# Gate product and bonus sum of the head pairs on 64x64 tiles, in a two-layer encoder trunk

## The chip, the cores and the metric

The kernel runs on one core of one Trainium2 chip. The metric is the device time of one execution in microseconds; a change is read from the medians of runs of both kernels on the same chip. Everything is fp32.

## What is computed

Two layers of a bidirectional encoder trunk over 256 tokens of width 1024: a SwiGLU feed-forward, a mixer of three branches, and a second feed-forward, each with norms and modulation. The change lies in one branch of the mixer, the RWKV-7 time mixing with 16 heads of 64. For it the reference computes, cut to what matters:

```python
gate = jax.nn.sigmoid(cg) @ g2                     # cg: (256, 160), g2: (160, 1024)
...
y = y_fwd + y_bwd                                  # two scans with a delta-rule state
yn = ((y - mu) * lax.rsqrt(var + RWKV_GN_EPS)).reshape(bsz, s, RWKV_DIM) * ln_w + ln_b
bonus = jnp.sum(rh * heads(k_dir[:, :, 0] + k_dir[:, :, 1]) * r_k, axis=-1, keepdims=True) * vh
out = (yn + bonus.reshape(bsz, s, RWKV_DIM)) * gate
```

## The kernel before

The kernel is written engine by engine, with every instruction's order fixed by hand and semaphores between the engines; an engine that waits lets nothing behind the wait pass. The 16 heads are worked on as 8 pairs (p = 0 to 7), two heads on the 128 partitions. Channels lie on partitions and the 256 tokens along the row, in CH = 4 chunks of L = 64. On the tensor engine (PE) one function, `pair_body`, issues a pair:

- the fill point "ops", then a wait for the pair's operands (`ops_ready`, DVE), then `pair_turn_y(p - 1)`, which turns the normalised y of the pair before (bank 0, left half);
- for each direction d the products of the chunk operands: 64x64 tiles, moving 192 or 64 columns, into banks 2 to 5. For d = 1 they wait until DVE and ACT have read those of d = 0; between the two lies the fill point "mid";
- the levels k0 to k4 of an inverse by halves, PE and DVE in turns (banks 2 to 5);
- the state steps j = 0 to 3: products into banks 4 (r), 5 (u), 0 (state) and 6 (y), each evacuated by DVE. At j = 0 also `pair_lora(p + 1)`, at j = 2 `pair_gate(p + 1)`, and after j = 3 `pair_bonus(p + 1)`, which turns the values of the next pair, issues the fill point "end", waits for DVE's product `bprod` and sums it over each head with a block matrix of ones, 128x128, into the right half of bank 0.

The fill products (`fill(p, point)`) are steps of another large projection, 64x64 tiles with 256 moving columns into banks 1 and 7, a fixed number of steps at each named point (`FILL_PAIR`).

The gate of a pair is a product over 160 rows: 128 of them in `lora[:, 2]` and 32 in `g2b`, both accumulated in the left half of bank 2. ACT evacuates it when `gate_done` is up, and evacuates fill items ahead of and behind that in its own fixed order. On POOL `next_pair` waits for `gate_done` before it loads the weights of the pair after (four DMAs), and then computes the power of the group norm.

On DVE, at the start of a pair: the norm of the pair before; a copy of the turned values, which waits for `bonus_done` (line 2616); `pair_ops`, four tensor products; `pair_scale(p - 1)`, which raises `yx_ready` (what the turn waits for); in pairs 2 to 7 two steps of a convolution (`convolve(2)`); `pair_finish(p - 1)`, three operations that wait for the turn; the product of the bonus with the values, which raises `bonus_evac`; and then the evacuations of the d = 0 products.

Each fp32 product is issued as two instructions, so counts in the profile are twice those of `mm` in the code. All calls of `mm` have the line 1039, those of the helpers `tt`, `ts` and `stt` on DVE lines 2228, 2231 and 2234.

Of the kernel before, what the change touches and what calls it, by code (L numbers as in the profile page):

```python
# [16 lines left out]
ALU = mybir.AluOpType  # L17
# [4 lines left out]
P = 128  # L22
D = 1024
KT = D // P
S = 256
# [13 lines left out]
L = 64  # L39
# [175 lines left out]
def build(nc, a, out):  # L215
    with ExitStack() as ctx:
# [19 lines left out]
        onesblk = sb("onesblk", [P, 2, L])  # L236
# [49 lines left out]
        cg = carve([S])  # L286
# [750 lines left out]
        def _(pe):  # L1037
            def mm(o, lhsT, rhs, start=True, stop=True):
                return pe.matmul(o, lhsT, rhs, start=start, stop=stop)  # L1039
# [209 lines left out]
            for l in range(DEPTH):  # L1249
# [142 lines left out]
                def pair_gate(q):  # L1392

                    pe.wait_ge(*lora_evac(l, q + 1))
                    mm(ps[:, 2, 0:S], lora[:, 2, :], cg[:, :], True, False)
                    mm(ps[:, 2, 0:S], g2b[:, :], cg2[:, :], False, True).then_inc(gate_done.sem, 1)

                def pair_bonus(q):

                    for c in range(CH):  # L1400
                        by_other_head(ps[:, 0, c * L:(c + 1) * L], rkv[:, 16 + q, c * L:(c + 1) * L], stack_i[:, :], to_other=True)
                    if q:
                        fill(q - 1, "end")
                    else:
                        fill(-1, "rates0")
                        fill(-1, "rates1")
                    pe.wait_ge(*decay_ready(l, q + 1))
                    mm(ps[:, 0, S:2 * S], onesblk[:, :, :].rearrange("p a b -> p (a b)"), bprod[:, :]).then_inc(bonus_done.sem, 1)

                def pair_turn_y(q):  # L1410

# [5 lines left out]
                def pair_body(p, first, last):  # L1417
# [8 lines left out]
                    for d in range(2):  # L1426
                        u = 2 * p + d
                        if d:
                            fill(p, "mid")
                            pe.wait_ge(*btm_evac(l, u))  # L1430
                            pe.wait_ge(*m2_evac(l, u))
                        for c in range(CH):
                            bank, at = 2 + c // 2, (c % 2) * 3 * L
                            moving = ar[:, d, c, :, :].rearrange("p u t -> p (u t)")
                            by_head(ps[:, bank, at:at + 3 * L], bdec[:, d, c, :], moving)
                            by_other_head(ps[:, 2 + bank, at:at + 3 * L], kdec[:, d, c, :], moving, to_other=True)
                            at = 6 * L + (c % 2) * L
                            ins = by_head(ps[:, bank, at:at + L], ar[:, d, c, 0, :], bdec[:, d, c, :])
                            keys = by_other_head(ps[:, 2 + bank, at:at + L], bdec[:, d, c, :], ar[:, d, c, 0, :], to_other=True)
                        ins.then_inc(m1_done.sem, 1)  # L1440
                        keys.then_inc(m2_done.sem, 1)
# [40 lines left out]
                    for j in range(CH):  # L1482
                        if j:
                            fill(p, f"s{j}")
                            pe.wait_ge(*s_evac(l, 3 * p + j))
                            for d in range(2):
                                c = chunk(d, j)
                                ins = by_other_head(ps[:, 4, d * L:(d + 1) * L], ar[:, d, c, 0, :], st8[:, j, d, :], False, d == 1,
                                                    to_other=True)
                            ins.then_inc(r_done.sem, 1)  # L1490
                            for d in range(2):
                                c = chunk(d, j)
                                by_head(ps[:, 6, c * L:(c + 1) * L], ar[:, d, c, 1, :], st8[:, j, d, :], False, False)
                                if j < CH - 1:
                                    state_share(j, d)
                        else:
                            for d in range(2):
                                for c in range(CH):
                                    values_share(ps[:, 6, c * L:(c + 1) * L], mk[:, d, c, L:2 * L], c, d == 0 and c == 0, False)
                            for d in range(2):  # L1500
                                state_share(j, d)
                        fill(p, f"r{j}")
                        if j == 0:
                            pe.wait_ge(*dd_ready(l, (p + 1) * 2 * LV))
                        pe.wait_ge(*r_evac(l, 4 * p + j + 1))
                        for d in range(2):
                            if d and j < CH - 1:
                                c = chunk(d, j + 1)
                                by_head(ps[:, 4, d * L:(d + 1) * L], mk[:, d, c, 0:L], vtm[:, c, :], d == 0, False)
                            ins = by_other_head(ps[:, 5, d * L:(d + 1) * L], dd[:, d, 1, chunk(d, j), :], rs[:, d, :])  # L1510
                            if d == 0 and j < CH - 1:
                                c = chunk(d, j + 1)
                                by_head(ps[:, 4, d * L:(d + 1) * L], mk[:, d, c, 0:L], vtm[:, c, :], d == 0, False)
                        ins.then_inc(u_done.sem, 1)
                        fill(p, f"u{j}")
                        pe.wait_ge(*u_evac(l, 4 * p + j + 1))
                        if j < CH - 1:
                            for d in range(2):
                                ins = by_head(ps[:, 0, d * L:(d + 1) * L], btm[:, d, chunk(d, j), :], us[:, j, d, :], False, d == 1)
                            ins.then_inc(s_done.sem, 1)  # L1520
                        for d in range(2):
                            c = chunk(d, j)
                            ins = by_head(ps[:, 6, c * L:(c + 1) * L], mb[:, d, c, L:2 * L], us[:, j, d, :], False,
                                          j == CH - 1 and d == 1)
                        if j == CH - 1:
                            ins.then_inc(y_done.sem, 1)
                        if j == 0 and not last:
                            pair_lora(p + 1)
                        if j == 2 and not last:
                            pair_gate(p + 1)  # L1530
                    if not last:
                        pair_bonus(p + 1)

# [690 lines left out]
        def _(dve):  # L2224
            own = Serial(dve, dve_own, settled)

            def tt(o, i0, i1, op):
                return dve.tensor_tensor(o, i0, i1, op)  # L2228
# [11 lines left out]
            def raised(ins, pair):  # L2240
                own.raise_(ins, *pair)
# [210 lines left out]
            for l in range(DEPTH):  # L2452
# [158 lines left out]
                def pair_body(p, first, last):  # L2611
# [7 lines left out]
                    if not first:  # L2619
                        pair_scale(p - 1)  # L2620
                        if p in CONV_AT_LEVELS:
                            convolve(2)
                        pair_finish(p - 1)
                    raised(tt(bonus, ps[:, 0, S:2 * S], rkv[:, 16 + p, :], ALU.mult),
                           bonus_evac(l, p + 1))
                    b4, b44 = [P, CH, L], [P, 2, 2, L]
                    for d in range(2):
# [401 lines left out]
```

## Time and profile before

| | |
|---|---|
| median of 3 runs | 2737.57 us (2735.68 to 2737.82) |
| profiled execution | 2737.22 us |
| its span | 2735.5 us, 66483 instructions |
| PE, matmuls | 2620.0 us busy (96%), 30077 instructions |
| DVE | 1413.6 us busy (52%), 2560 |
| ACT | 499.4 us busy (18%), 1016 |
| POOL | 232.0 us busy (8%), 372 |
| chain that ended last | PE 81%, DVE 11%, ACT 3%, issue 2%, DMA 2%, POOL 1% |

A matmul is busy from its start to the end of its results, so several are in flight at once and a busy PE need not be a full one. PEld is the load of the stationary operand, which overlaps with matmuls. "Issue" is time in which an engine waited for nothing that the profile shows. The granted clock of PE (PEclk) is a share of 2.4 GHz: 1.00, or 0.50, which is 1.2 GHz.

### The profile page before, as it was taken

What the parts mean: (1) busy time and instruction counts of PE and PEld (TensorE: products, weight loads), DVE (VectorE), ACT (ScalarE), POOL (GpSimd) and SP (SyncE); (2) the same over time, 40 slices, a digit from 0 to 9 for tenths busy, and PEclk for the clock granted to TensorE, in tenths of its full rate; (3) what the DMA queues carried; (4) which work ended last, traced back from release to release, by engine and by line L of the source; (5) the groups of instructions that cost most, each with busy time, mean ns of one, the idle gap of its engine ahead of it and who ended that gap; (6) DMA issues with size and microseconds to landing.
All of it is one profiled execution on the core that took longest, in us unless ns stands there. A gap on an engine that the chain in (4) does not pass through costs nothing.

```text
span 2735.5 us, 66483 instructions
## 1 busy us (share of the span) xinstructions
PE 2620.0 (96%) x30077; PEld 1906.3 (70%) x30077; DVE 1413.6 (52%) x2560; ACT 499.4 (18%) x1016; POOL 232.0 (8%) x372
## 2 busy tenths in 40 slices
PE   6999999999999999999999999999999899999999
PEld 6777877777775555577787778777778745546776
DVE  3552465677775856312035425456787768562001
ACT  1000223122222332100010011322222223221000
POOL 6000102000001101100000010110000011100000
PEclk9999999999999999999999999999999999999999
DMA  9894433322327542484469734423222275424452
GB/s 364 309 337 151 133 117 123 111 83 92 116 80 239 169 168 94 144 291 165 157 242 340 271 128 142 152 91 113 87 83 88 91 253 191 143 96 154 138 168 93
DMA packets 226348, 445.12 MB, mean 163 GB/s; under 512 B 7545, under 2 KB 102327, under 8 KB 226065
## 3 DMA queue, kind: packets, MB, share of 16 engines
q1 hardware_dynamic: 211376, 395.59, 41.5%
q0 software_dynamic: 12960, 38.98, 4.5%
q8 instruction: 236, 3.87, 0.6%
q10 hardware_dynamic: 1728, 6.29, 0.6%
q14 instruction: 48, 0.39, 0.0%
HBM read 422.88 MB, written 17.96 MB: 161 GB/s over the span
## 4 chain that ended last, share of the span: by engine, by line
PE 81%; DVE 11%; ACT 3%; issue 2%; DMA 2%; POOL 1%; DVEq 0%; ACTq 0%; SPq 0%; POOLq 0%
PE ps L1039 79%; DVE scratch L2228 5%; DVE scratch L2231 2%; DVE scratch L2234 1%; DVE gbc L2234 1%; PE ps L1068 1%; DVE scratch L2544 1%; DMA scratch<-in_ada_w 1%; DMA ring<-in_w_in 1%; DMA scratch<-acs_scratch 0%; DMA acs_scratch<-scratch 0%; ACT scratch L2053 0%; ACT scratch L2051 0%; ACT scratch L2200 0%; DVE x L2234 0%
## 5 line engine op out<-in xcount | busy, mean ns | idle before, releaser
L1039 PE MATMUL ps<-hT,ring 64*64 64x256 f32 (+3 forms) x9472 | 1147.9, 367 | 8.3 <-issue 3.1
L1039 PEld LDWEIGHTS ps<-hT,ring 64*64 64x64 f32 (+2 forms) x9472 | 943.0, 160 | 155.9 <-issue 35.8
L1039 PE MATMUL ps<-scratch 64*64 64x32 f32 (+6 forms) x15264 | 846.7, 255 | 56.8 <-DVE scratch L2228 16.1
L1039 PEld LDWEIGHTS ps<-scratch 64*64 64x64 f32 (+2 forms) x15264 | 592.6, 140 | 332.3 <-issue 206.2
L2228 DVE TENSOR_TENSOR scratch<-scratch,ps 128x256 f32<-128x256 f32 (+3 forms) x314 | 155.2, 494 | 661.1 <-ACT scratch L1895 533.1
L1039 PE MATMUL ps<-ring,hT 64*64 64x256 f32 (+2 forms) x2816 | 425.4, 421 | 5.3 <-DVE scratch L2234 2.6
L1039 PEld LDWEIGHTS ps<-ring,hT 64*64 64x64 f32 (+1 forms) x2816 | 228.7, 149 | 143.3 <-issue 116.8
L2228 DVE TENSOR_TENSOR scratch<-scratch 128x512 f32<-128x512 f32 (+4 forms) x426 | 276.1, 648 | 75.4 <-ACTq L2035 31.8
L1039 PE MATMUL ps<-ring,scratch 128*128 128x512 f32 x512 | 234.7, 593 | 0.5
L2234 DVE SCALAR_TENSOR_TENSOR scratch<-scratch,ccol 128x1024 f32<-128x1024 f32 x120 | 154.2, 1285 | 15.2 <-DMA scratch<-in_ada_w 11.3
L1895 ACT ACTIVATE scratch<-ps 128x512 f32<-128x512 f32 x40 | 23.9, 597 | 746.1 <-PE ps L1039 746.1
L1039 PEld LDWEIGHTS ps<-ring,scratch 128*128 128x128 f32 x512 | 92.3, 190 | 88.8 <-issue 87.9
L2228 DVE TENSOR_TENSOR scratch<-ps,lvl 128x128 f32<-128x128 f32 (+1 forms) x224 | 73.9, 330 | 70.5 <-PE ps L1039 68.2
L2231 DVE TENSOR_SCALAR scratch<-scratch 128x64 f32<-128x64 f32 (+6 forms) x256 | 85.7, 335 | 40.6 <-ACTq L2202 15.4
L2234 DVE SCALAR_TENSOR_TENSOR scratch<-ps,der,scratch 128x255 f32<-128x255 f32 (+1 forms) x112 | 54.0, 482 | 92.2 <-ACTq L1920 88.7
L837 POOL TENSOR_TENSOR stat<-stat,mhalf 128x1 f32<-128x1 f32 x24 | 14.6, 609 | 994.2 <-DVE stat L2231 994.2
L1990 ACT ACTIVATE scratch<-ps 128x512 f32<-128x512 f32 x48 | 26.5, 595 | 257.6 <-PE ps L1039 257.6
L1918 ACT ACTIVATE scratch<-ps,der 128x256 f32<-128x256 f32 (+1 forms) x56 | 26.6, 474 | 146.3 <-PE ps L1039 145.0
L2228 DVE TENSOR_TENSOR scratch<-ps,gbc 128x512 f32<-128x512 f32 x24 | 16.6, 692 | 58.4 <-ACTq L1821 57.7
L930 POOL TENSOR_TENSOR scratch<-scratch 128x1024 f32<-128x1024 f32 x8 | 19.8, 2471 | 305.9 <-ACT scratch L1957 305.9
L2228 DVE TENSOR_TENSOR scratch<-ps,rmask 128x512 f32<-128x512 f32 x64 | 44.3, 691 | 2.2
L2234 DVE SCALAR_TENSOR_TENSOR scratch<-scratch,prm 128x254 f32<-128x254 f32 (+2 forms) x80 | 38.7, 484 | 2.8
(228 smaller groups left out, 1392.8 us busy)
## 6 DMA issues: line engine op xcount, KB each, us to landing
ring<-in_w_in SPq DMA_DIRECT2D x56, 2048.0 KB, 9.0
ring<-in_ffn_w SPq DMA_DIRECT2D x88, 1024.0 KB, 9.0
scratch<-in_ada_w SPq DMA_DIRECT2D x35, 2048.0 KB, 16.2
scratch<-in_ffn_w SPq DMA_DIRECT2D x44, 1024.0 KB, 5.0
ring<-in_w_branch_mamba SPq DMA_DIRECT2D x8, 2048.0 KB, 8.0
scratch<-acs_scratch POOLq DMA_DIRECT2D x24, 512.0 KB, 5.8
scratch<-fill_scratch SPq DMA_DIRECT2D x16, 512.0 KB, 8.7
ring<-in_w_branch_rwkv SPq DMA_DIRECT2D x4, 2048.0 KB, 11.1
```

The lines of the kernel that those rows point to most:

```text
L837: pool.tensor_tensor(stat[:, to + t:to + t + 1], stat[:, mean + t:mean + t + 1], mhalf[:, 0:1], ALU.pow).then_inc(rstd_ready.sem, 1)
L930: pool.tensor_tensor(v, v, zsig, ALU.mult).then_inc(silu_product.sem, 1)
L1039: return pe.matmul(o, lhsT, rhs, start=start, stop=stop)
L1068: ins = pe.transpose(ps[:, 4 + 2 * t + kt // 4, (kt % 4) * P:(kt % 4 + 1) * P], of[:, t, kt * P:(kt + 1) * P], ident[:, :])
L1895: act.activation(sgm[:, j % 2, :], ps[:, 2 * (g % 2), :], ACT.Sigmoid).then_inc(ffn_sig.sem, 1)
L1918: own.step(act.activation(dst, ps[0:cols, 2 * pair + m // 2, (m % 2) * S:(m % 2 + 1) * S], ACT.Identity, scale=der[0:cols, ds(mcol, 1)]))
L1990: act.activation(dst, ps[:, FILL_BANKS[r], :], ACT.Identity).then_inc(fill_evac.sem, 1)
L2228: return dve.tensor_tensor(o, i0, i1, op)
L2231: return dve.tensor_scalar(o, i0, s1, s2, op0, op1)
L2234: return dve.scalar_tensor_tensor(out=o, in0=i0, scalar=s, in1=i1, op0=op0, op1=op1)
L2544: own.step(dve.tensor_tensor_scan(gi.rearrange(f512), reset[:, :, :].rearrange("p a b -> p (a b)"), lwb.rearrange(f512), 0.0, ALU.mult, AL ...
```

## The change

The gate product is done in two halves. At j = 2 the first half: rows 0 to 63 of `lora` as two 64x64 tiles, and `g2b` as two tiles of 32 rows and 64 columns. At j = 3, after the step's last product, the second half: rows 64 to 127 of `lora` as two 64x64 tiles, which raises `gate_done`. The bonus sum of pairs 1 to 7 becomes two 64x64 products, one for each head, into the right half of bank 5 in place of bank 0; pair 0 keeps its old form, and its gate too. As bank 5 is also written by the products of d = 0, these now wait for `bonus_evac`.

```diff
+                def pair_gate_first(q):
+
+                    pe.wait_ge(*lora_evac(l, q + 1))
+                    for w, low in ((lora[0:64, 2, :], cg[0:64, :]), (g2b[:, :], cg2[:, :])):
+                        for c in range(2):
+                            cols = slice(64 * c, 64 * c + 64)
+                            mm(ps[cols, 2, 0:S], w[:, cols], low, low.shape[0] == 64, False)
+
+                def pair_gate_second(q):
+
+                    for c in range(2):
+                        cols = slice(64 * c, 64 * c + 64)
+                        ins = mm(ps[cols, 2, 0:S], lora[64:P, 2, cols], cg[64:P, :], False, True)
+                    ins.then_inc(gate_done.sem, 1)
...
                     pe.wait_ge(*decay_ready(l, q + 1))
-                    mm(ps[:, 0, S:2 * S], onesblk[:, :, :].rearrange("p a b -> p (a b)"), bprod[:, :]).then_inc(bonus_done.sem, 1)
+                    if q:
+                        for h in range(2):
+                            hh = slice(L * h, L * h + L)
+                            ins = mm(ps[hh, 5, S:2 * S], onesblk[hh, h, :], bprod[hh, :])
+                    else:
+                        ins = mm(ps[:, 0, S:2 * S], onesblk[:, :, :].rearrange("p a b -> p (a b)"), bprod[:, :])
+                    ins.then_inc(bonus_done.sem, 1)
...
                             fill(p, "mid")
                             pe.wait_ge(*btm_evac(l, u))
                             pe.wait_ge(*m2_evac(l, u))
+                        else:
+                            pe.wait_ge(*bonus_evac(l, p + 1))
...
                         if j == 2 and not last:
-                            pair_gate(p + 1)
+                            pair_gate_first(p + 1)
+                        if j == 3 and not last:
+                            pair_gate_second(p + 1)
...
-                    raised(tt(bonus, ps[:, 0, S:2 * S], rkv[:, 16 + p, :], ALU.mult),
+                    raised(tt(bonus, ps[:, 5 if p else 0, S:2 * S], rkv[:, 16 + p, :], ALU.mult),
                            bonus_evac(l, p + 1))
```

## Rows read from the trace of the kernel before

**Rows 1.** The page, part 1: busy time, share of the span, instructions.
```profile
PE 2620.0 (96%) x30077; PEld 1906.3 (70%) x30077; DVE 1413.6 (52%) x2560; ACT 499.4 (18%) x1016; POOL 232.0 (8%) x372
```

**Rows 2.** Windows, layer 0: length, PE, PEld, DVE, ACT, POOL busy, PEclk, DMA share, GB/s.
```profile
418.00:850.00 432.00, 400.90 (x10472) 326.56 (x10472) 304.96 (x697) 95.64 (x179) 37.70 (x50) 0.99 0.31 103
```

**Rows 3.** Timeline (start, us, what, count), step 2 to 3: loads, then DVE.
```profile
734.43 0.30 PEld L1039 LDWEIGHTS ps<-scratch 128*128 128x128 f32 x2
...
735.06 0.29 PEld L1039 LDWEIGHTS ps<-scratch 32*128 32x128 f32 x2 [0.33 <-issue]
735.69 0.15 PEld L1039 LDWEIGHTS ps<-scratch 64*64 64x64 f32 x3 [0.33 <-issue]
...
734.72 0.54 DVE L2231 TENSOR_SCALAR scratch<-scratch 128x64 f32<-128x64 f32 x2
```

**Rows 4.** Groups by form, 589.8 to 593.2, PE: busy us, mean ns.
```profile
L1039 PE MATMUL ps<-hT,ring 64*64 64x256 f32 x64 | 3.7, 376 | 0.0
```

**Rows 5.** Timeline of PE around the bonus sum of pair 3.
```profile
580.16 0.83 PE L1039 MATMUL ps<-hT,ring 64*64 64x256 f32 x12
580.92 0.70 PE L1039 MATMUL ps<-scratch,onesblk 128*128 128x256 f32 x2
581.55 0.66 PE L1039 MATMUL ps<-hT,ring 64*64 64x256 f32 x8
```

**Rows 6.** Timeline of pair 3, from the norm's power to the d = 1 weights.
```profile
582.72 1.03 POOL L915 TENSOR_TENSOR scratch<-scratch,mhalf 128x4 f32<-128x4 f32 x1 [3.42 <-DVE scratch L2231]
...
587.65 0.57 PE L1039 MATMUL ps<-stack_i,scratch 64*64 64x64 f32 x14
...
588.01 0.38 PE L1039 MATMUL ps<-scratch 64*64 64x192 f32 x2
...
588.41 0.54 DVE L2231 TENSOR_SCALAR scratch<-ps,prm 128x256 f32<-128x256 f32 x1 [0.91 <-PE ps L1039]
...
589.91 0.42 DVE L2228 TENSOR_TENSOR scratch<-ps,scratch 128x256 f32<-128x256 f32 x1
...
590.36 0.42 DVE L2228 TENSOR_TENSOR scratch<-ps,lvl 128x256 f32<-128x256 f32 x1
...
596.25 0.42 DVE L2228 TENSOR_TENSOR scratch<-ps,lvl 128x256 f32<-128x256 f32 x1 [0.75 <-PE ps L1039]
```

**Rows 7.** Timeline: PE resumes after a copy by DVE.
```profile
565.60 0.29 DVE L2678 COPY scratch<-ps 128x128 f32<-128x128 f32 x1
...
565.95 1.95 PE L1039 MATMUL ps<-scratch 64*64 64x64 f32 x51 [1.68 <-DVE scratch L2678]
```

**Rows 8.** Timeline of pair 0: bonus product, d = 0 products, their first evacuation.
```profile
426.29 0.42 DVE L2228 TENSOR_TENSOR scratch<-ps,scratch 128x256 f32<-128x256 f32 x1
...
426.36 1.99 PE L1039 MATMUL ps<-scratch 64*64 64x192 f32 x64 [0.91 <-issue]
...
428.45 0.42 DVE L2228 TENSOR_TENSOR scratch<-ps,lvl 128x256 f32<-128x256 f32 x1 [1.73 <-PE ps L1039]
```

**Rows 9.** Timeline of DVE in pair 4, ahead of the d = 1 evacuation.
```profile
651.38 0.42 DVE L2228 TENSOR_TENSOR scratch<-ps,lvl 128x256 f32<-128x256 f32 x1 [0.16 <-PE ps L1039]
```

**Rows 10.** Timeline of pair 6: first d = 0 product, bonus product.
```profile
747.66 0.37 PE L1039 MATMUL ps<-scratch 64*64 64x192 f32 x1
...
749.56 0.42 DVE L2228 TENSOR_TENSOR scratch<-ps,scratch 128x256 f32<-128x256 f32 x1
```

**Rows 11.** Idle times of PE, windows behind them, groups by form in the first.
```profile
714.09 1.18 PE L1039 MATMUL ps<-scratch 64*64 64x32 f32 x34 [2.41 <-issue]
...
1858.82 0.28 PE L1039 MATMUL ps<-scratch 64*64 64x64 f32 x3 [2.36 <-issue]
...
714.00:717.40 3.40, 3.31 (x71) 3.32 (x75) 1.15 (x4) 0.00 (x0) 0.00 (x0) 0.50 0.10 37
...
1858.80:1862.20 3.40, 3.34 (x82) 2.81 (x86) 2.15 (x4) 0.00 (x0) 0.00 (x0) 1.00 0.02 5
...
L1039 PE MATMUL ps<-hT,ring 64*64 64x256 f32 x10 | 1.8, 648 | 0.0
```

## The prediction

> **What bounds the kernel now.** I read the busy table of the page first: TensorE (PE) has work in flight for 96% of the span [rows 1]. So look next for how tightly the pair stage, the only one that the change touches, is filled: one stretch per layer, by windows; in that of layer 0 (432 us) PE is busy 400.9 us and VectorE (DVE) 305.0, and the other is like it [rows 2]. PE there runs two things in one fixed order of instructions: the steps of the pair, which wait for DVE and back, and pieces of the fill products between them, a written number at each point. Since the amount of fill at each point is fixed, an idle microsecond of PE is not filled by anything else, and whoever is later at a point sets the time. So the third view is the timeline of the places where the edits lie.
>
> **The gate product, before.** In the timeline of step 2 to step 3 of one pair [rows 3] the weights of the 128x128 product load at 734.43, those of the 32x128 product at 735.06 and the next 64x64 weights at 735.69, with 0.33 us of idle loader between. Each product is issued as two streams of 256 columns. What a stream takes can be read from the fill: 64 streams of 256 columns on 64x64 tiles keep PE busy for 3.7 us, the last of them 376 ns in flight [rows 4], so 3.3 / 63 = 0.053 each, and as four tiles run side by side, 0.21 us for one. From load to load 1.26 us pass for 4 streams, 0.85 us: each change of form costs (1.26 - 0.85) / 2 = 0.2 us. With the third change, into the first form, the gate takes about 1.4 us of PE. DVE had released step 3 at 734.72 + 0.54 = 735.26 [rows 3], so 0.3 to 0.4 us of it stood on the chain.
>
> **The gate product, after.** First half: two products on rows 0 to 63 (two streams, 0.43 us, the two column tiles beside each other), then g2b's, which has only 32 rows, another 0.43 us. The question is whether 32x64 among 64x64 is a change of form too. The row that is nearest is 128x128 to 32x128, where it cost 0.2 us [rows 3]; I take that it changes twice here (0.15 to 0.2 each). Then the first half takes about 1.15 us in place of 1.4: gain 0.25. The other end: no change of form, 0.85 us, and the gain is capped by DVE's release, at 0.37. The Trainium skill, "TensorEngine Tiling (Array Packing)", Key Properties, says that changing the tiling mode, not just the tile, drains TensorE; it lists 32-row and 64-row tiles as different modes, which the 0.33 us of idle loader ahead of the 32x128 weights agrees with. By it the gain is the 0.25, without it the 0.37. Second half: 2 products on rows 64 to 127 after step 3, 0.43 us where nothing runs beside it, 0.21 us where the other two tiles are used meanwhile by the turning of the values that follows. So the gate as a whole costs PE 1.06 to 1.6 us against 1.4.
>
> **What the later gate_done does to queues.** It comes some 2.8 us later. On ACT the evacuation of the gate is behind it, and behind that the evacuations that belong to "end"; only in pair 4 does a fill item end at "u3", so there the next item can start up to 0.8 us later, twice in all, at most 1.6 us. On POOL next_pair waits for it: four DMA issues of 0.55 us and then the group norm's power, which starts at 582.72 in an ordinary pair [rows 6]; the issues ended about 3.4 us before that and would now end about 0.6 us before. The weights themselves are needed a pair later, about 45 us. I cost both at nothing; if POOL were late, DVE has 3.3 us of ops between.
>
> **The bonus product.** Before: the last fill product starts at 580.16 + 0.83 - 0.38 = 580.61, the first after it at 581.55 plus 0.05 (0.43 in flight in place of 0.38) [rows 5]; of the 0.99 us between, 0.21 would pass anyway, so the bonus costs 0.78 us: 0.43 of streams and two changes of form. After, for q >= 1: the two diagonal tiles, each 0.43 us, no change of form: 0.21 us where the fill products that follow use the other two tiles, 0.43 where they don't. Gain 0.35 to 0.57 us, less the second gate half, 0.21 to 0.43.
>
> **Gain per pair.** 0.25 + 0.35 - 0.43 = 0.17 at least where the tiles don't overlap (0.05 with some loss at the edges), 0.37 + 0.57 - 0.21 = 0.73 at most. I take 0.33, since DVE, not PE, sets the start of the values' copy in most pairs, and it gains from the first term alone. 14 pairs: 4.6 us (0.7 to 10).
>
> **The new wait.** Bank 5 is written by the d = 0 products of the same pair, so PE now waits for bonus_evac before the first of them. What is ahead of that on DVE? See the ordinary pair [rows 6]: PE turns y at 587.65 and starts the d = 0 products right behind, at 588.01; DVE finishes the pair before from 588.41 on and multiplies the bonus at 589.91, ending 590.33, all behind that turn. Before, these 2 us of DVE lay beside the 1.8 us of the d = 0 products (64 streams in 1.99 us, the last still in flight at the end [rows 8]). Now they are in sequence. PE resumes about 0.1 us after DVE's release, as at 565.89 to 565.95 and the slightly longer first product [rows 7]. So PE waits 590.33 + 0.1 - 588.01 = 2.42 us. Behind the wait on PE are the d = 0 products, the "mid" fill and the d = 1 products: nothing moves ahead of it. DVE for its part goes on at 590.36 with the d = 0 weights; now these come 2.09 us after the first product (426.36 to 428.45 in the first pair, where DVE was waiting [rows 8]), so at 590.43 + 2.09 = 592.5, 2.16 us later.
>
> In pairs 1 to 3 PE leads: DVE waits 0.75 us for the d = 1 products [rows 6]. They pay the whole 2.42. In pairs 4 to 7 DVE is nearly level (0.16 us of wait in pair 4 [rows 9]), so they pay 2.16 to 2.42; I take 2.2. Where DVE itself is late at the turn the wait is no shorter: in pair 6 the products start at 747.66 and the bonus ends at 749.56 + 0.42 = 749.98, 2.42 with the resumption [rows 10]. In pair 0 there is no y to finish; the bonus is 0.42 us right after ops: 426.71 + 0.1 - 426.36 = 0.45. Sum: 6 x 2.42 + 8 x 2.2 + 2 x 0.45 = 33.0 us. After the d = 1 products come the levels, a strict exchange of PE and DVE, which absorbs nothing; the longer idle times later in a pair (1.68 us at 564.27) end with an ACT chain that itself starts from a fill item of this pair, so they move along.
>
> **The clock.** Each pair gets a new PE idle time of about 2.2 us. Idle times of that size occur before: after 2.41 us the granted clock is 0.50 (its 1.2 GHz level) for 3.4 us and more, after 2.36 us it is 1.00 [rows 11], and of that second kind there are three in the pair stages (2.22 to 2.36 us). At 0.50 a 64x256 stream has 648 ns in flight [rows 11] against 376 at full clock [rows 4]. So 1 in 4 of the like idle times was followed by the low level; it costs half of 3.4 us, 1.7, where PE sets the pace, twice that if it lasts twice as long. Expected of 14: 3.5 times, 6 us; none at least, 7 times 2 us at most.
>
> **Sum.** The profiled execution took 2737.22 us, span 2735.5, in line with the median 2737.57. 2737.2 + 33.0 - 4.6 + 6 = 2771.6 us; I forecast 2771. Bounds: 2737.2 + 33.0 - 10 = 2760 with the largest gains and no fall of the clock; 2737.2 + 33.0 - 0.7 + 14 + 1.6 = 2785.
>
> **The rivals.**
> 1. *The wait costs as above, and the clock never falls for it* (three of four like idle times kept it): 2737.2 + 33 - 4.6 = 2765.6, between 2760 and 2769. Chance 0.30. My forecast, with falls in some pairs (2769 to 2785): 0.48.
> 2. *Part of the wait is absorbed later in the pair*, by the 1.2 to 2.4 us idle times that each pair has after its levels, if what they wait for is not moved along (a weight load, the queue's own feeding: the 2.41 us are named "issue"). If it swallows 1 us in 14 pairs: 2752 to 2757. Against: the chain before them starts from fill work of the pair. Chance 0.12.
> 3. *The other side: no slower.* The place is the four full-width products. If all of their 1.4 + 0.78 = 2.18 us vanished, because the tiled streams run wholly beside other tiles' work, 14 pairs gain 30.5 us against 33.0: 2739.7, no change that can be told (0.2% is 5.5 us, about what a measurement of this kernel can tell from none). It decides from a gain of 2 us in a pair on. Against: the first gate half alone has two streams one after the other on the same tiles, and DVE's release caps its gain at 0.37. Chance 0.06 for within 0.2%, 0.03 for faster.
> 4. *The edit doesn't wait as it reads*, because bonus_evac is already up: excluded in all but pair 0 by the order on DVE, where the finishing of the pair before needs the turn that PE issues just ahead of the wait. It and anything else that I have not named: 0.01, counted as slower.
>
> Slower is 0.48 + 0.30 + 0.12 + 0.01 = 0.91; same 0.06; faster 0.03. The range that holds 8 in 10 is 2756 to 2785.
>
> **What would show it.** PE's wait ahead of the first 64x192 products of each pair, ended by DVE's tensor product, near 2.2 us, 14 times, and about 0.45 twice; on DVE an idle of about 2.1 us after the bonus, which ends with PE; the gate's first half with 32x64 weights and an idle of the loader around them (else they are no change of form); fill products straight behind the bonus; stretches at 0.50 behind some of the new idle times. Wrong would be: DVE's release ahead of PE's arrival, pairs that are not 1.7 to 2.3 us longer, or a clock that falls in most pairs.

## The result, and the profile after

| | median us (runs) | ratio to before, 95% interval |
|---|---|---|
| before, beside it | 2737.07 (2735.68 to 2737.82; 4) | |
| after | 2780.2 (2774.59 to 2782.7; 4) | 1.0155 (1.0141 to 1.017) |

The change makes the kernel slower by 43 us, 1.6%. The forecast was 2771 and the range 2756 to 2785. The profiled execution took 2780.07 us, its span is 2778.3 us, and the mean granted clock over it is 0.986, where it was 0.993 before.

The page, part 1 (busy time, share of the span, instructions), to be laid beside [rows 1]:

```profile
PE 2633.5 (95%) x30217; PEld 1920.2 (69%) x30217; DVE 1411.2 (51%) x2560; ACT 498.7 (18%) x1016; POOL 231.3 (8%) x372
```

PE has 140 instructions more and 13.5 us more of busy time in a span that is 42.8 us longer. So most of the loss is not work but idle time, and busy time has grown although no large product was added: a first sign of slower streams. The pair stage of layer 0, by windows, to be laid beside [rows 2]:

```profile
424.00:874.00 450.00, 401.41 (x10497) 330.55 (x10490) 298.06 (x683) 92.64 (x175) 37.23 (x50) 0.96 0.28 95
```

It is 18 us longer with the same 401 us of PE. The granted clock in it has gone from 0.99 to 0.96. The waits of PE (total us, times, longest), before and then after, name the idle time:

```profile
PE ps L1039 <- DVE scratch L2228: 22.5, 68, 3.2
```

```profile
PE ps L1039 <- DVE scratch L2253: 53.3, 82, 3.2
```

Line 2253 is the same helper as 2228, moved down by the diff. The row has 14 waits more and 30.8 us, and is made up of two changes: 14 waits of 2.08 to 2.11 us and the two of pair 0 (1.40 us each) are new, together 32.2 us, and two of 0.8 us are gone, which stood ahead of the d = 1 products of pair 1. The timeline of pair 3 (start, us, engine, what, count; in brackets the idle time before and what ended it), to be laid beside [rows 6]:

```profile
597.84 0.63 PE L1039 MATMUL ps<-stack_i,scratch 64*64 64x64 f32 x16
598.60 0.54 DVE L2256 TENSOR_SCALAR scratch<-ps,prm 128x256 f32<-128x256 f32 x1 [0.86 <-PE ps L1039]
599.18 0.88 DVE L2253 TENSOR_TENSOR scratch<-scratch 128x256 f32<-128x256 f32 x2
600.10 0.42 DVE L2253 TENSOR_TENSOR scratch<-ps,scratch 128x256 f32<-128x256 f32 x1
600.58 2.00 PE L1039 MATMUL ps<-scratch 64*64 64x192 f32 x64 [2.10 <-DVE scratch L2253]
602.67 0.42 DVE L2253 TENSOR_TENSOR scratch<-ps,lvl 128x256 f32<-128x256 f32 x1 [2.15 <-PE ps L1039]
```

The turn of y, three finishing operations and the bonus product (600.10) are now one chain, at the end of which PE resumes, 0.06 us after DVE's 600.52. DVE then idles for 2.15 us while the d = 0 products run. From the start of the turn to the first d = 0 product it is 600.58 - 597.84 = 2.74 us, where it was 588.01 - 587.65 = 0.36 [rows 6]: the products are 2.38 us late. The row's 2.10 us are the idle part of that, counted from the end of the last turn product in flight. The wait stands where the prediction put it, on both engines, and with the 2.2 to 2.42 us of the working. In pair 0, which has no y to finish, PE's idle time went only from 0.91 us [rows 8] to 1.40:

```profile
427.63 1.99 PE L1039 MATMUL ps<-scratch 64*64 64x192 f32 x64 [1.40 <-DVE scratch L2253]
```

In pair 4 the same wait of 2.10 us has another end. The 64 products behind it last 3.50 us and not 2.00:

```profile
657.95 3.50 PE L1039 MATMUL ps<-scratch 64*64 64x192 f32 x64 [2.10 <-DVE scratch L2253]
```

Windows behind the wait (columns as in [rows 2]), pair 4 and then pair 3:

```profile
658.20:661.60 3.40, 3.40 (x68) 2.90 (x64) 0.07 (x1) 0.08 (x1) 0.00 (x0) 0.50 0.99 314
...
600.60:604.00 3.40, 3.40 (x96) 2.89 (x100) 1.26 (x3) 0.53 (x2) 0.00 (x0) 1.00 0.98 303
```

Groups by form in the first of these (busy us, mean ns of one; idle before it):

```profile
L1039 PE MATMUL ps<-scratch 64*64 64x192 f32 x32 | 3.3, 499 | 2.1 <-DVE scratch L2253 2.1
```

At 0.50, the 1.2 GHz level, PE issues 68 products in these 3.4 us against 96, and one is in flight for 499 ns. Six of the 14 waits of 2.10 us are followed by such a fall (pairs 1, 2, 4 and 6 of layer 0, 4 and 7 of layer 1). Added up over the two pair stages, the clock is low for 54.6 us, against 23.9 before. Of the 30.7 us more, 20.5 are the six stretches of 3.4 us behind these waits; the rest lies elsewhere in the pairs.

The gate's first half in the timeline of the loader, and DVE's release of step 3, to be laid beside [rows 3]:

```profile
642.38 0.65 PEld L1039 LDWEIGHTS ps<-scratch 64*64 64x64 f32 x20 [0.38 <-DVE scratch L2703]
...
643.27 0.54 DVE L2256 TENSOR_SCALAR scratch<-scratch 128x64 f32<-128x64 f32 x2
...
643.42 0.19 PEld L1039 LDWEIGHTS ps<-scratch 32*64 32x64 f32 x4 [0.39 <-issue]
...
644.00 0.34 PEld L1039 LDWEIGHTS ps<-scratch 64*64 64x64 f32 x16 [0.38 <-DVE scratch L2256]
```

The loader idles for 0.39 us ahead of the 32x64 weights, as it did for 0.33 ahead of the 32x128 weights before: 32x64 among 64x64 is a change of form, as the prediction took it to be. That agrees with the rule of the Trainium skill that it weighed ("TensorEngine Tiling (Array Packing)", Key Properties). The 0.38 us behind them are less clear, since step 3 also waits for DVE: DVE releases it at 643.27 + 0.54 = 643.81, 0.20 us into that idle time, and the loader resumes 0.19 us later. Before, it resumed 0.43 us after the release (735.26 and 735.69 [rows 3]), so step 3 now follows DVE 0.24 us sooner, and so it is within 0.01 us in all 14 pairs. The bonus sum, to be laid beside [rows 5]:

```profile
648.08 1.02 PE L1039 MATMUL ps<-hT,ring 64*64 64x256 f32 x13
648.74 0.38 PE L1039 MATMUL ps<-scratch,onesblk 64*64 64x256 f32 x2
648.75 0.57 PE L1039 MATMUL ps<-hT,ring 64*64 64x256 f32 x2
648.95 0.38 PE L1039 MATMUL ps<-scratch,onesblk 64*64 64x256 f32 x2
649.02 0.81 PE L1039 MATMUL ps<-hT,ring 64*64 64x256 f32 x9
```

Fill products start 0.01 us after the first pair of bonus streams and 0.07 us after the second (648.75, 649.02), and not after their ends; by the code they have the two tiles that the bonus leaves free. The tiles do what they were said to.

### The profile page after: what moved, and what is told of

It is laid out like the page before. It is cut to its first block, busy times and chain, and to the rows that moved or that the text cites. A ratio compares the mean times of both kernels' runs of the same rounds, so it can differ in the third digit from the quotient of the medians.

```text
span 2778.3 us, 66765 instructions
## 1 busy us (share of the span) xinstructions
PE 2633.5 (95%) x30217; PEld 1920.2 (69%) x30217; DVE 1411.2 (51%) x2560; ACT 498.7 (18%) x1016; POOL 231.3 (8%) x372
## 4 chain that ended last, share of the span: by engine, by line
PE 81%; DVE 12%; ACT 3%; issue 2%; DMA 1%; POOL 1%; DVEq 0%; ACTq 0%; SPq 0%; POOLq 0%
PE ps L1039 79%; DVE scratch L2253 5%; DVE scratch L2256 2%; DVE scratch L2259 1%; DVE gbc L2259 1%; PE ps L1068 1%; DVE scratch L2569 1%; DMA scratch<-in_ada_w 1%; ACT scratch L2078 0%; ACT scratch L2076 0%; DMA scratch<-acs_scratch 0%; DMA acs_scratch<-scratch 0%; ACT scratch L2225 0%; DVE x L2259 0%; POOL scratch L998 0%
## 5 line engine op out<-in xcount | busy, mean ns | idle before, releaser
L1039 PE MATMUL ps<-scratch 64*64 64x32 f32 (+8 forms) x15376 | 857.9, 259 | 81.5 <-DVE scratch L2253 46.9
L1039 PEld LDWEIGHTS ps<-scratch 64*64 64x64 f32 (+3 forms) x15376 | 596.0, 142 | 361.0 <-issue 197.1
L1039 PE MATMUL ps<-ring,hT 64*64 64x256 f32 (+2 forms) x2816 | 431.8, 426 | 6.6 <-issue 3.7
L1039 PEld LDWEIGHTS ps<-ring,hT 64*64 64x64 f32 (+1 forms) x2816 | 235.5, 152 | 144.1 <-issue 117.1
L2259 DVE SCALAR_TENSOR_TENSOR scratch<-scratch,ccol 128x1024 f32<-128x1024 f32 x120 | 154.2, 1285 | 13.7 <-DMA scratch<-in_ada_w 9.7
L1920 ACT ACTIVATE scratch<-ps 128x512 f32<-128x512 f32 x40 | 23.9, 597 | 745.6 <-PE ps L1039 745.6
```

What stands on the lines that cost most here:

```text
L1920: act.activation(sgm[:, j % 2, :], ps[:, 2 * (g % 2), :], ACT.Sigmoid).then_inc(ffn_sig.sem, 1)
L2259: return dve.scalar_tensor_tensor(out=o, in0=i0, scalar=s, in1=i1, op0=op0, op1=op1)
```

## The experiments

The 95% intervals reach 0.0009 to 0.0022 to either side, 2.5 to 6 us. In the table and below, "excess" is (ratio - 1) x 2738 us, 2738 being the rounded median of before in these runs.

| kernel | median us (runs) | ratio, interval | excess us |
|---|---|---|---|
| after | 2780.2 (4) | 1.0155 (1.0141 to 1.017) | 42.4 |
| e3, the wait alone | 2778.29 (4) | 1.0142 (1.0127 to 1.0157) | 38.9 |
| e2, bonus sum and wait alone | 2776.24 (4) | 1.0142 (1.012 to 1.0164) | 38.9 |
| e5, after, PE kept busy in the wait | 2765.78 (4) | 1.0102 (1.0087 to 1.0117) | 27.9 |
| e7, after, wait two chunks later | 2760.2 (4) | 1.0082 (1.0064 to 1.0101) | 22.5 |
| e1, gate halves alone | 2747.1 (10) | 1.0029 (1.0014 to 1.0044) | 7.9 |
| e4, after, bonus product early | 2741.02 (10) | 1.001 (1.0 to 1.002) | 2.7 |
| e8, only the order of e4 | 2738.25 (12) | 1.0005 (0.9996 to 1.0014) | 1.4 |
| e6, e4 with the old gate | 2734.2 (12) | 0.9988 (0.9978 to 0.9997) | -3.3 |
| e10, e4, first half, late signal | 2733.8 (12) | 0.9983 (0.9972 to 0.9994) | -4.7 |
| e9, e4, first half, early signal | 2729.59 (6) | 0.9968 (0.9956 to 0.998) | -8.8 |

What the clock takes can be estimated for every run from its mean granted clock, which is recorded to 0.001 (2.7 us). (1 - clock) x span is what the low level costs if PE sets the pace all the while, so it is an upper bound. Its means are 36.8 us for after, 36.1 for e2, 31.2 for e3, 28.3 for e7, 25.3 for e1, 22.5 for e4, 22.3 for e10, 19.6 for e6 and e8, 19.4 for e5, 16.8 for e9, and 19.6 to 20.6 for before beside the experiments, with standard errors of 0.7 to 3.3 us.

**e3: the wait alone, in the kernel before.**

```diff
                             pe.wait_ge(*m2_evac(l, u))
+                        else:
+                            pe.wait_ge(*bonus_evac(l, p + 1))
```

> The kernel before with nothing but the new wait: PE waits for bonus_evac ahead of the d = 0 products, gate and bonus sum in their old form and bank. Theory: 14 waits of about 2.1 us idle (2.2 to 2.4 us of delay) and two of 0.45 us, 33 us, and some falls of the clock to 0.50 behind them, 5 to 12 us: 2773 to 2784, as slow as the changed kernel or slower by the few us which the tiles save. Rival (the wait is partly absorbed by later idle times, and the tiled forms themselves cost the rest): 2752 to 2765.

Measured 38.9 us more than before. The row of its waits is that of after, 82 times:

```profile
PE ps L1039 <- DVE scratch L2230: 53.6, 82, 3.2
```

With no product changed, the wait alone brings 38.9 of the 42.4 us; the difference of 3.5 us lies inside the intervals. So the tiles did not win back the 4.6 us of the working.

**e1: the gate in halves alone.** After, with the bonus sum as before and no wait (cut from the difference to after).

```diff
-                    if q:
-                        for h in range(2):
...
-                        else:
-                            pe.wait_ge(*bonus_evac(l, p + 1))
```

> The kernel before with the gate in two halves alone: the bonus sum keeps its 128x128 form and bank 0, and there is no new wait. Theory (the new wait and the falls of the clock behind it make the whole loss; the gate's halves are a small gain): step 3 starts about 0.4 us earlier and the second half costs 0.2 to 0.4 us where the values are turned, so 1 to 8 us faster than before, about 2732. Rival (the halves cost what they save, since the 32-row part still changes the form twice): within 2 us of before. Second rival (the later gate_done delays POOL or ACT): slower than before by 3 us or more.

Measured 7.9 us slower than before, with the interval clear of 1, 0.56 us in each of 14 pairs. The expectation had a gain of 1 to 8 us; the prediction's own terms for the gate, 0.25 to 0.37 less 0.21 to 0.43, run from a loss of 0.18 to a gain of 0.16 in a pair. By the estimate above up to 25.3 - 19.6 = 5.7 of the 7.9 us are clock.

**e5: after, PE kept busy during the wait.** Twenty products of the matrix of ones, on data that nothing depends on, go ahead of the wait in pairs 1 to 7; the step d = 0 overwrites what they leave.

```diff
                         else:
+                            if p:
+                                for _ in range(5):
+                                    for r in range(2):
+                                        for c in range(2):
+                                            rr, cc = slice(64 * r, 64 * r + 64), slice(64 * c, 64 * c + 64)
+                                            mm(ps[cc, 2 if r == c else 4, 0:S], onesblk[rr, c, :], hT[rr, 0, :])
                             pe.wait_ge(*bonus_evac(l, p + 1))
```

> The changed kernel, with 20 additional 64x64 products of 256 columns (five on each of the four tiles, 2.1 us of streams) in pairs 1 to 7 ahead of the new wait, into banks which the products behind the wait overwrite; they are read by nobody. The delay by the wait stays, but PE is not idle in it. Theory (the falls of the clock cost 8 to 12 us of the loss): the granted clock stays 1.00 behind the waits and the time is 2768 to 2774. Rival (the falls are there but cost nothing, since DVE sets the pace behind them): 2778 to 2784, as the changed kernel.

Measured 27.9, so 14.5 us less than after, for more work on PE, and a little below the 2768 to 2774 us of the expectation. Its timeline in pair 4, the pair in which the clock fell after the change:

```profile
647.63 2.33 PE L1039 MATMUL ps<-hT,onesblk 64*64 64x256 f32 x38
649.41 0.42 DVE L2259 TENSOR_TENSOR scratch<-ps,scratch 128x256 f32<-128x256 f32 x1
649.89 2.00 PE L1039 MATMUL ps<-scratch 64*64 64x192 f32 x64
651.99 0.42 DVE L2259 TENSOR_TENSOR scratch<-ps,lvl 128x256 f32<-128x256 f32 x1 [2.15 <-PE ps L1039]
```

and the window behind the wait:

```profile
650.00:653.40 3.40, 3.40 (x96) 2.86 (x100) 1.34 (x3) 0.61 (x2) 0.00 (x0) 1.00 1.00 317
```

The d = 0 products start at the same point of DVE's order and DVE idles for the same 2.15 us, so the wait is still there in full; only PE isn't idle in it, and the clock stays at 1.00. In the two pair stages it is low for 27.3 us, against 54.6 after the change. Half of the difference, 13.7 us, is what streams at half the rate would cost if PE set the pace all the while, and the runs show 14.5. All runs agree with the two profiled ones: the mean granted clock is 0.985 to 0.988 in the four of after and 0.991 to 0.996 in the four of e5, by the estimate above 36.8 - 19.4 = 17.4 us at most. So this part of the loss is the clock, not the wait.

**e4: after, with the bonus product moved up on DVE.** The bonus gets two buffers in turn, and its product stands right behind the copy of the values, ahead of the operand products, the scale, the convolution and the finishing of the pair before.

```diff
+        bonuses = (bonus, merged[:, 1, 0:S])
...
                           vtm_ready(l, p + 1))
+                    raised(tt(bonuses[p % 2], ps[:, 5 if p else 0, S:2 * S], rkv[:, 16 + p, :], ALU.mult),
+                           bonus_evac(l, p + 1))
                     dve.wait_ge(*exps_ready(l, p + 1))
```

> The changed kernel, but DVE multiplies the bonus right behind the copy of the values, into one of two buffers in turn, so that bonus_evac is up long before PE asks for it. All tiles are as in the changed kernel. Theory: the 2.1 us idle times ahead of the d = 0 products are gone and with them the falls of the clock; what is left is the gain of the tiles, 0.3 to 0.7 us a pair: 2724 to 2734, faster than before. DVE's order moves the operands 0.46 us later, which the fill at ops covers. Rival (the tiled forms cost something themselves, or the operands' 0.46 us are on the chain): 2737 to 2745.

Measured 2.7: 39.7 of the 42.4 us are gone. The expectation had 2724 to 2734 us, so the gain of the tiles did not appear; 2741 lies in the range of its rival, by which the tiled forms cost something themselves (e1, e6 and e8 tell which). The timeline of its pair 3:

```profile
582.06 0.42 DVE L2642 COPY scratch<-ps 128x256 f32<-128x256 f32 x1
582.52 0.42 DVE L2254 TENSOR_TENSOR merged<-ps,scratch 128x256 f32<-128x256 f32 x1
...
586.99 0.57 PE L1040 MATMUL ps<-stack_i,scratch 64*64 64x64 f32 x14
587.35 0.38 PE L1040 MATMUL ps<-scratch 64*64 64x192 f32 x2
...
587.45 1.93 PE L1040 MATMUL ps<-scratch 64*64 64x192 f32 x62
```

The wait instruction is still in the program, but what it waits for is done at 582.94, 4.4 us ahead of PE's arrival; the d = 0 products follow the turn at once. What cost the 40 us was the place of one DVE operation of 0.42 us.

Between e5 and e4 lies the pure wait without its clock: 27.9 - 2.7 = 25.2 us, less than 14 x 2.38 = 33.3. Some 8 us of it came back, more than half of it in pair 1 of the two layers. There PE had already waited for DVE ahead of the d = 1 products. The first d = 0 and d = 1 products of pair 1 of layer 1, in e4 and then in e5:

```profile
1823.93 0.38 PE L1040 MATMUL ps<-scratch 64*64 64x192 f32 x2
...
1831.09 1.99 PE L1040 MATMUL ps<-scratch 64*64 64x192 f32 x64 [0.81 <-DVE scratch L2254]
```

```profile
1838.92 1.99 PE L1039 MATMUL ps<-scratch 64*64 64x192 f32 x64
...
1845.06 1.94 PE L1039 MATMUL ps<-scratch 64*64 64x192 f32 x64
```

From the one to the other it is 7.16 us in e4 and 6.14 in e5, and the same in layer 0: 1.0 us of the new wait takes the place of an old one, in each layer. The longest idle time after the levels of the same pair, again in e4 and then in e5:

```profile
1857.92 0.40 PE L1040 MATMUL ps<-scratch 64*64 64x64 f32 x12 [2.66 <-issue]
```

```profile
1872.51 0.56 PE L1039 MATMUL ps<-scratch 64*64 64x64 f32 x20 [1.14 <-issue]
```

Here an idle time that nothing in the profile releases is 1.5 us shorter, as rival 2 has it; this is one case, and no run shows what ends it. From copy of the values to copy of the values pair 1 of layer 0 is 1.3 us longer in e5 than in e4 and pair 1 of layer 1 1.1 us shorter, while pairs 2 to 6 of the two layers are 1.7 to 2.95 us longer in nine cases of ten and 0.3 in the tenth.

**e2: the bonus sum on tiles and the wait, the old gate.**

```diff
-                            pair_gate_first(p + 1)
-                        if j == 3 and not last:
-                            pair_gate_second(p + 1)
+                            pair_gate(p + 1)
```

> The changed kernel with the gate in its old form: bonus tiles in bank 5 and the new wait. Theory (wait 29 us, falls of the clock 10 to 14, gate halves 0 to 5): 2770 to 2778. Rival (the gate's halves save time): 2783 to 2788.

Measured 38.9, the same as e3. With the wait in place the falls of the clock scatter the runs (2769.81 to 2781.79), and this comparison can't tell a gain of a few microseconds from none. The kernels in which PE doesn't wait (e6 and e8) do it better.

**e7: after, with the wait where bank 5 is first written.** Chunks 0 and 1 of d = 0 go into other banks, so only chunks 2 and 3 need the bonus out of the way.

```diff
-                        else:
-                            pe.wait_ge(*bonus_evac(l, p + 1))
                         for c in range(CH):
+                            if d == 0 and c == 2:
+                                pe.wait_ge(*bonus_evac(l, p + 1))
```

> The changed kernel with the new wait moved behind the d = 0 products of chunks 0 and 1, which write banks 2 and 4 only, so that it stands right ahead of the first product into bank 5. Theory: 0.9 us of products lie beside the 2.1 us wait, idle 1.2 us; 12 us less of wait and most of the clock's 14 us: 2752 to 2762. Rival (the clock's share is not tied to the length of the idle time): 2765 to 2769.

Measured 22.5, 19.9 us better than after and as expected. The timeline of PE in pair 3, which shows the products in two parts:

```profile
592.51 1.05 PE L1039 MATMUL ps<-scratch 64*64 64x192 f32 x30
594.78 1.11 PE L1039 MATMUL ps<-scratch 64*64 64x192 f32 x32 [1.22 <-DVE scratch L2253]
```

The idle time is 1.22 us in place of 2.10, 14 x 0.88 = 12.3 us less. In the profiled execution none of these 14 idle times is followed by 0.50, and the clock is low for 27.3 us of the pair stages, as in e5. But that execution was the fastest of the four (2755.32 us, the others 2758.56 to 2763.01). Over all four the estimate above gives 28.3 us, between the 19.4 of e5 and the 36.8 of after: the shorter wait frees the clock in part, by some 8.5 us, and 12.3 + 8.5 = 20.8 agrees with the 19.9.

**e6 and e8: the early bonus product with the old gate, and with the old bonus sum too.** e6 is e4 with `pair_gate(p + 1)` at j = 2 as before. e8 also has the 128x128 bonus sum in bank 0 and no wait, so that only DVE's order differs from before. e6 against after, cut, and then e8 against before, cut:

```diff
-                            pair_gate_first(p + 1)
-                        if j == 3 and not last:
-                            pair_gate_second(p + 1)
+                            pair_gate(p + 1)
```

```diff
+                    raised(tt(bonuses[p % 2], ps[:, 0, S:2 * S], rkv[:, 16 + p, :], ALU.mult),
+                           bonus_evac(l, p + 1))
...
-                    raised(tt(bonus, ps[:, 0, S:2 * S], rkv[:, 16 + p, :], ALU.mult),
-                           bonus_evac(l, p + 1))
```

> The early bonus product with the bonus sum on 64x64 tiles in bank 5, and the gate in its old form (128x128 and 32x128, in one piece at j = 2). Theory (the second half of the gate and the evacuations behind it cost what the first half saves; the bonus tiles alone save PE 0.3 to 0.5 us a pair where PE leads at the turn): 1 to 6 us faster than before, and 3 to 8 us faster than the early bonus with the gate in halves. Rival (the bonus tiles save nothing either, as DVE sets the pace): within 2 us of before and of the early bonus with the gate in halves.

> The kernel before with DVE's early bonus product alone: gate and bonus sum in their old forms and banks, no new wait. Theory (the order on DVE is free, since the operands' 0.46 us are covered by the fill at ops): within 3 us of before; its difference to the early bonus with bonus tiles and old gate is what those tiles save. Rival (the operands come late): 4 to 8 us slower than before.

Measured -3.3 for e6 and 1.4 for e8. The order alone gives nothing (the interval holds 1). The bonus sum on tiles is worth -3.3 - 1.4 = -4.7 us, 0.34 in each of 14 pairs, and their intervals (0.9978 to 0.9997, and 0.9996 to 1.0014) overlap by a hair. Rows bear it out. The copy of the values and the first d = 0 product of pair 3, in e8 and then in e6:

```profile
583.95 0.42 DVE L2632 COPY scratch<-ps 128x256 f32<-128x256 f32 x1
...
589.30 0.38 PE L1040 MATMUL ps<-scratch 64*64 64x192 f32 x2
```

```profile
585.61 0.42 DVE L2640 COPY scratch<-ps 128x256 f32<-128x256 f32 x1
...
590.61 0.38 PE L1040 MATMUL ps<-scratch 64*64 64x192 f32 x2
```

From the one to the other it is 5.35 us in e8 and 5.00 in e6. The gain is 0.31 to 0.37 us in pairs 1 to 4 and 7 of both layers and nothing in pairs 5 and 6 (4.80 in both kernels), 3.5 us in all. The gate in halves costs 2.7 + 3.3 = 6.0 us (e4 against e6), which agrees with the 7.9 of e1; by the estimate above up to 22.5 - 19.6 = 2.9 of the 6.0 are clock. e6 is the version that computes all of the reference and is faster than both kernels, by 0.12% (0.03 to 0.22) than the one before: 2734.2 us against 2737.72 beside it.

**e9 and e10: why the gate in halves costs.** Both are e4 with the second half left out. e9 raises `gate_done` with the first half, e10 with the last turn of the values, about where the second half stood.

```diff
-                        if j == 3 and not last:
-                            pair_gate_second(p + 1)
```

> The early bonus product with bonus tiles and the first half of the gate alone: the second half (rows 64 to 127 of the gate's weights) is left out, so the gate is incomplete, and gate_done is raised by the first half at j = 2. Theory (what the gate in halves loses lies in the second half and in the later gate_done, not in the first half): 2730 to 2734, as fast as the early bonus with the old gate (2734) or 1 to 4 us faster. Rival (the 32-row tiles with their two changes of form cost it): 2738 to 2742, like the early bonus with the gate in halves (2741).

> The same with gate_done raised late, by the last product that turns the values behind j = 3, where the gate in halves would raise it or a little later; the second half is left out here too. If the late gate_done costs (ACT's evacuations in pair 4, POOL's loads): 2 to 4 us slower than with gate_done at j = 2. If the streams of the second half cost: as fast as with gate_done at j = 2, and 4 to 8 us faster than with both halves (2741).

Measured -8.8 and -4.7. From e6 to e9 the gate shrinks to its first half: 5.5 us less. From e9 to e10 only the signal moves: 4.1 us more. From e10 to e4 the streams of the second half come in: 7.4 us more. The intervals of e6, e9 and e10 overlap in part, so of these three steps only the last is beyond doubt by the medians, and the clock may have a part in the first two (16.8 us in e9, by the estimate above, against 19.6 in e6 and 22.3 in e10). Rows give part of the last one: from the copy of the values to the first d = 0 product, the same stretch as above, it is 4.80 to 5.00 us in e9 and e10 and 4.8 to 5.4 in e4, 3.6 us more over the 14 pairs. The middle one has rows of its own. At the end of pair 4 a fill product waits for ACT; before, after, e9 and e10 in turn:

```profile
684.62 1.53 PE L1039 MATMUL ps<-hT,ring 64*64 64x256 f32 x24 [0.43 <-ACT scratch L1990]
```

```profile
699.67 0.38 ACT L2098 ACTIVATE scratch<-ps 128x256 f32<-128x256 f32 x1 [2.89 <-PE ps L1039]
699.95 1.08 ACT L2015 ACTIVATE scratch<-ps 128x512 f32<-128x512 f32 x2
701.18 1.53 PE L1039 MATMUL ps<-hT,ring 64*64 64x256 f32 x24 [1.29 <-ACT scratch L2015]
```

```profile
681.63 1.09 PE L1040 MATMUL ps<-hT,ring 64*64 64x256 f32 x16 [0.43 <-ACT scratch L2015]
```

```profile
686.57 0.66 PE L1040 MATMUL ps<-hT,ring 64*64 64x256 f32 x8 [1.55 <-ACT scratch L2017]
```

Where the signal is early the idle time is 0.43 us, where it is late 1.29 to 1.55. ACT reads the gate (699.67) only when `gate_done` comes, and the evacuation that PE needs stands behind it in ACT's order. The prediction had named just this, up to 0.8 us twice, and set it to nothing; it is 0.9 to 1.1 us each time. It is there in both layers and goes with the signal alone: 1.29 us in after, e1, e4, e5 and e7, 1.55 in e10, and 0.43 in the six kernels that raise it at j = 2. That makes about 2 of the 4.1 us. The rest of that step is inside the interval.

## Why the prediction came out as it did

The total held, but in part by luck: one term was too large and the two others erred the other way. The working had 33.0 for the wait, 6 for the clock and -4.6 for the tiles: 34.4. The runs have 25.2, 14.5 and 2.7 (e4, which is the whole change without its wait): 42.4.

- **The new wait: right in place and mechanism, its sum too large.** It is there 14 times at 2.10 us and twice as a small one, PE and DVE trade the same 2 us, and e3 with the wait and nothing else shows nearly the whole loss. Its length in one pair, 2.38 us in pair 3, is that of the working (2.42). The pure loss was 25.2 us (e5 less e4), not 33.0, since some 8 us came back. The working took pair 3 for pairs 1 to 3; in pair 1 PE had a wait of 0.8 us for DVE ahead of the d = 1 products, which it did not look at, and 1.0 us of the 2.38 went into that in each layer. So rival 2 took part, mostly in pair 1; it had expected 1 us in every pair. The working had the argument that the idle times after the levels move along with the pair; for the one shown above, which the profile names "issue", it doesn't hold.
- **The clock: right in mechanism, too small by half.** One like idle time in four was followed by 0.50 in the trace of before; of the new ones it was 6 of 14 (7 of 14 in e3, 5 of 14 in e2). The cost was 14.5 us, not 6. A share that was read from four cases was too weak a base, and low stretches elsewhere in the pairs (10.2 of the 30.7 us) were not counted at all. Rival 1, the wait with the clock untouched, is what e5 builds, and it ended at 2765.8, where the rival had 2765.6; but that it met is chance, as its two terms were each off, 25.2 for 33.0 and 2.7 for -4.6. The Trainium skill, "TensorE: Matmul & The Clock Gate", "A second HAM failure mode: psum-queue depth-cycling", tells of a kernel in which frequent small idle times between groups of matmuls made the clock go to and fro, while a typical matmul still looked like one at full clock. The trace agrees: pair 3 shows its 64 products in 2.00 us as before, and the loss sits in the 54.6 - 23.9 = 30.7 us of added low time elsewhere.
- **The gate in halves: the step that failed.** The first half does what the working said: the change of form is there, and step 3 follows DVE 0.24 us sooner, where the working had 0.25. By the medians the gain from e6 to e9 is 5.5 us, 0.39 a pair, which is more than these rows explain. The second half was charged with 0.21 to 0.43 a pair and cost 7.4 / 14 = 0.53 by the medians; rows show 3.6 us of that as streams, some 0.3 in each of the ten pairs where PE leads, so it is not their size that was missed. The later `gate_done`, costed at nothing, cost 1.7 to 2.2 us by the rows of pair 4 and about 4 by the medians. Together 6.0 us lost, where the working had the gate near even. What stood against it had been seen and not priced: the queue on ACT is behind the signal. How the rest divides between the clock (2.9 us at most) and the terms here is open. On POOL the four loads now end shortly ahead of the power of the group norm, 0.6 us by the working and 0.61 by the row of POOL below, where it was 3.42 [rows 6], and POOL still waits for DVE there; that part is free.
- **The bonus on tiles: right, at the low end.** 0.34 us in a pair by e6 against e8, where the working had 0.35 to 0.57; the fill products begin beside it.
- **Rival 3, no slower: fell.** The four full-width products did not vanish. The best that the runs show of both gains, e9, which leaves out half of the gate, is 8.8 us, where the rival needs 30.

In one place the cause is not settled. After the change a small operation of the norm on DVE, ahead of the copy of the values, takes 0.29 us:

```profile
648.39 0.29 DVE L2256 TENSOR_SCALAR scratch<-scratch 128x4 f32<-128x4 f32 x1
...
650.34 1.03 POOL L915 TENSOR_TENSOR scratch<-scratch,mhalf 128x4 f32<-128x4 f32 x1 [0.61 <-DVE scratch L2256]
```

It took 0.17 us before. It takes 0.28 to 0.30 in nine of 16 cases in each of the five kernels that have the gate's second half (after, e1, e4, e5, e7), and 0.17 to 0.19 in all cases in the other seven. It lengthens DVE's chain by 0.12 us each time, 1.1 us in all, and is part of the 7.4 us of the second half. What makes it slower I have not tried.

## What to carry to other kernels

When a result moves to a bank (a part of the memory that PE writes into) that something else writes, the price isn't the evacuation but all that the reading engine has in its fixed order ahead of it; here 2.1 us in 14 pairs for an operation of 0.42 us, and moving that operation up with a second buffer took the loss away, where shortening PE's work on the bonus sum gained 4.7 us. An idle time that is put into PE's stream can cost twice, once as time and once through the clock behind it (here 25 us and 14.5 us): fill it with harmless products before you judge a wait, as e5 does, and the two can be told apart. Splitting a product to hide a part of it moves its signal too: list what is queued behind that signal on every engine, and price the first entry that a later stage waits for.

## What the runs showed of the hardware

- After 14 idle times of PE of the same 2.10 us, with like work ahead and behind, the granted clock fell to 0.50 six times and stayed at 1.00 eight times. With idle times of 1.22 us in the same place (e7) none of the 14 was followed by 0.50 in the profiled execution; the mean granted clock of the four runs was 0.989 to 0.991, between the 0.985 to 0.988 of after and the 0.991 to 0.996 of e5, in which PE was kept busy.
- Ahead of weights of 32x64 behind 64x64 the loader idled for 0.39 us, in all 14 pairs, as it did for 0.33 us ahead of 32x128 behind 128x128.
- Products on two of the four 64x64 tiles leave the other two free: fill products start 0.01 and 0.07 us after the two pairs of bonus streams, each of which has 0.38 us in flight.
